# Order of the products in the two passes whose weights are still being split, and the place of the samples' pooling

**Profile.** How to read it: one execution, slowest core, us unless ns; L and a number is a source line. 1 busy time by engine, 2 the same in 40 slices (tenths; PEclk the granted TensorE clock), 3 DMA queues, 4 the chain that set the end, 5 groups by cost and what they waited for, 6 DMA issues and landing times. The chain is left out here.

```text
span 1375.4 us, 18490 instructions
## 1 busy us (share of the span) xinstructions
PE 1293.3 (94%) x6698; PEld 953.9 (69%) x6698; DVE 866.8 (63%) x787; ACT 779.7 (57%) x887; POOL 201.4 (15%) x207
## 2 busy tenths in 40 slices
PE   7999899999999999888999999999999999964998
PEld 4767576674565566556777778877777778853886
DVE  5434411123545667464888888888888888846554
ACT  5434311123445567535777777777778777834453
POOL 3001100000000000001122222222222222110000
PEclk9999899999999999999999999999999999986999
DMA  8756656461111111295799999999999999923552
GB/s 301 266 204 240 221 168 228 156 221 48 46 47 46 47 47 47 100 392 217 290 369 375 381 388 381 376 379 370 374 364 377 376 382 370 350 88 126 200 210 110
DMA packets 63866, 332.66 MB, mean 242 GB/s; under 512 B 12543, under 2 KB 12831, under 8 KB 49838
## 3 DMA queue, kind: packets, MB, share of 16 engines
q1 hardware_dynamic: 45374, 281.29, 52.7%
q0 software_dynamic: 18432, 50.56, 10.1%
HBM read 309.08 MB, written 39.74 MB: 254 GB/s over the span
## 5 line engine op out<-in xcount | busy, mean ns | idle before, releaser
L1336 DVE TENSOR_TENSOR w_lo<-w_gate,w_hi 128x2048 fp32r<-128x2048 f32 x64 | 146.6, 2293 | 32.8 <-ACT w_hi L1332 32.8
L1336 DVE TENSOR_TENSOR w_lo<-w_down,w_hi 128x2048 fp32r<-128x2048 f32 x64 | 146.4, 2287 | 12.4 <-ACT w_hi L1332 12.4
L1134 DVE TENSOR_TENSOR_SCAN keep<-keep 128x512 f32<-128x512 f32 (+3 forms) x96 | 88.6, 964 | 87.9 <-ACT beta L1061 87.9
L1336 DVE TENSOR_TENSOR w_lo<-w_up,w_hi 128x2048 fp32r<-128x2048 f32 x64 | 143.6, 2285 | 0.0
L407 PE MATMUL p_z<-w_in_hi,xT_hi 128*128 128x512 f32 (+1 forms) x288 | 119.7, 415 | 9.5 <-DVE w_in_lo L532 9.5
L1332 ACT ACTIVATE w_hi<-w_down 128x2048 fp32r<-128x2048 f32 x64 | 122.6, 1915 | 0.0
L1332 ACT ACTIVATE w_hi<-w_up 128x2048 fp32r<-128x2048 f32 x64 | 122.4, 1913 | 0.0
L1332 ACT ACTIVATE w_hi<-w_gate 128x2048 fp32r<-128x2048 f32 x62 | 118.5, 1913 | 0.0
L408 PE MATMUL p_z<-w_in_lo,xT_hi 128*128 128x512 f32 (+1 forms) x288 | 114.6, 398 | 0.0
L409 PE MATMUL p_z<-w_in_hi,xT_lo 128*128 128x512 f32 (+1 forms) x288 | 114.4, 397 | 0.0
L1347 PE MATMUL p_g<-w_hi,xeT_hi 128*128 128x512 f32 x256 | 104.1, 407 | 2.5 <-DVE xeT_lo L1555 2.5
(11 more groups left out here) (261 smaller groups left out, 2506.1 us busy)
## 6 DMA issues: line engine op xcount, KB each, us to landing
w_gate<-in_w_experts SPq DMA_DIRECT2D x32, 2048.0 KB, 12.8
w_up<-in_w_experts SPq DMA_DIRECT2D x32, 2048.0 KB, 15.9
w_down<-in_w_experts SPq DMA_DIRECT2D x32, 2048.0 KB, 8.0
v_sb<-in_cache_kT SPq DMA_DIRECT2D x64, 256.0 KB, 6.6
w_in_raw<-in_cache_v SPq DMA_DIRECT2D x64, 256.0 KB, 3.8
xT_raw<-in_xT_all POOLq DMA_DIRECT2D x16, 512.0 KB, 5.5
y_loaded<-expert_rows SPq DMA_DIRECT2D x8, 1024.0 KB, 6.9
x_res<-in_x_all POOLq DMA_DIRECT2D x9, 512.0 KB, 5.4
```

What stands on the lines that cost most here:

```text
L1134: ins = dve.tensor_tensor_scan(out=row, data0=row, data1=row, initial=first, op0=ALU.mult, op1=ALU.bypass)
L1336: dve.tensor_tensor(out=w_lo[slot][:], in0=chunk_of(c, par), in1=w_hi[slot][:], op=ALU.subtract).then_inc(lo_ready, 1)
```

**Old kernel.**

| what | value |
|---|---|
| median of 3 runs (lowest, highest) | 1370.99 us (1369.13, 1376.37) |
| the profiled execution: its own time, its span | 1377.2 us, 1375.4 us |
| TensorE (PE) busy, share of the span | 1293.3 us, 94% |
| mean granted TensorE clock | 0.972 |
| pass 0, first product to first product of pass 1 | 9.51 to 23.12 us |
| pass 9, first product to first product of pass 10 | 137.60 to 152.31 us |
| start of one 128x512 product to the next, clock 1.00 / 0.50 | 0.227 / 0.427 us |
| PE busy, 180 to 260 us | 80.0 of 80.0 us |

**Computes.**

```python
def project(x, g_mix, w_in, g_q, g_k):
    z = rmsnorm(x, g_mix) @ w_in        # (rows x 1024) @ (1024 x 2048) -> q | k | v | u
    ...

def pool_mix(u_ext, n_new, start_pos, w_pool, s_pool):
    # for each of 4 channel groups (windows 2, 4, 8, 16): mean over the window minus the row itself
    ...
    y = jnp.einsum('btgc,gcd->btgd', pooled, w_pool.astype(jnp.float32)).reshape(b, n_new, c)
    return (y * s_pool.astype(jnp.float32)).astype(u_ext.dtype)
```

**Modification.** In passes 0 and 9 (T == 0) all products with the high part of the weights come first, for all eight k, and each waits for the high part alone; then come all products with the low part, with the work of `between` behind them. The samples' pooling moves from k = 3 to k = 6 of pass 10 (T == 1), its map from the end of pass 10 to k = 2 of pass 11 (T == 2).

```diff
                     if rnd == 1 and T > 0:
-                        if k == 3:
+                        if k == (6 if T == 1 else 3):
                             pooling(T - 1)
-                        if k == KD - 1:
+                        if k == 2 and T == 2:
+                            pool_map(0)
+                        if k == KD - 1 and T > 1:
                             pool_map(T - 1)
...
+                    r = rows_of(T)
+                    if T == 0:
+
+                        for k in range(KD):
+                            pe.wait_ge(whi_ready, rnd * KD + k + 1)
+                            for n in range(2):
+                                z, cs = p_z[par][r, n * CHUNK:(n + 1) * CHUNK], slice(n * CHUNK, (n + 1) * CHUNK)
+                                pe.matmul(z, x_hi[par][:, k, r], w_hi[:, k, cs], start=(k == 0), stop=False)
+                                pe.matmul(z, x_lo[par][:, k, r], w_hi[:, k, cs], start=False, stop=False)
+                        for k in range(KD):
+                            pe.wait_ge(wlo_ready, rnd * KD + k + 1)
+                            for n in range(2):
+                                z, cs = p_z[par][r, n * CHUNK:(n + 1) * CHUNK], slice(n * CHUNK, (n + 1) * CHUNK)
+                                ins = pe.matmul(z, x_hi[par][:, k, r], w_lo[:, k, cs], start=False, stop=(k == KD - 1))
+                            if k == KD - 1:
+                                ins.then_inc(z_done, 1)
+                            between(i, k)
+                        continue
                     for k in range(KD):
-                        if T == 0:
-                            pe.wait_ge(wlo_ready, rnd * KD + k + 1)
                         for n in range(2):
-                            r = rows_of(T)
                             z, cs = p_z[par][r, n * CHUNK:(n + 1) * CHUNK], slice(n * CHUNK, (n + 1) * CHUNK)
                             pe.matmul(z, x_hi[par][:, k, r], w_hi[:, k, cs], start=(k == 0), stop=False)
                             pe.matmul(z, x_hi[par][:, k, r], w_lo[:, k, cs], start=False, stop=False)
```

**Forecast.** TensorE was taken as the limit in the input projection, never idle between 180 and 260 us. 10.2 us gained up to the end of pass 10, less 0.8 us in pass 0, gave 9.4 us: 1361.6 us, between 1357 and 1369 us.

**Effect.** The edit hardly moved the run time (-0.2%).

| | before | after |
|---|---|---|
| median of 20 runs (lowest, highest), us | 1374.21 (1369.13, 1379.53) | 1371.27 (1367.79, 1375.48) |
| ratio after / before, 95% interval | | 0.998 (0.997 to 0.9989) |
| profiled execution: time, span, us | 1377.2, 1375.4 | 1368.36, 1366.5 |
| mean granted clock of the profiled execution | 0.972 | 0.974 |

The change gains 2.9 us, 0.2% (interval 1.5 to 4.1 us). So the difference between the two traces can't be taken for what the change does. A second measurement of the same pair gave 1.8 us (interval -0.3 to 4.0 us).

A forecast was written before the change was run, and what follows sets the result against it.

The forecast's parts named there:

- The idle time would shrink from 5.07 to about 1.5 us: Pass 10, ahead of the samples' pooling: TensorE arrives at about 162.1 instead of 158.9 us, idle 1.5 instead of 5.07 us.
- the constants' landing: Ahead of the samples' pooling: the landing hangs on transfer, not on TensorE, and should stay near 163.5 us.
- An idle time that short would leave the clock at 1.00: At the samples' pooling: about 1.5 us idle, like elsewhere, keeps the full clock; pooling 2.9 us instead of 5.76.
- Pass 0 would lose 0.8 us and end at 23.9 us: Pass 0: last high part ends at 19.38 us, then 20 products at 0.227 us; end 23.9 instead of 23.12 us.
- Pass 9 would gain its 0.90 us wait: Pass 9: the 0.90 us wait for the key pages goes, their burst coming behind 40 products instead of 24.
- The map would cost the same in the next pass: The samples' pooling's map moves into the next pass at its old cost.
- The forecast's own alternative: At the samples' pooling: the clock merely falls all the same, about 5 us gained, 1366 us; no separate chance given.

**Why the prediction was wrong.**

The forecast was 9.4 us gained, 1361.6 us; measured were 2.9 us gained and 1371.27 us, above the range of 1357 to 1369 us. The change's main cause of gain is the idle time ahead of the samples' pooling, 5.0 us in two traces of the kernel before and 2.03 and 1.72 us in two traces of the changed one. The main cause of the missing gain is TensorE's clock: it still halves at the pooling, and over all runs it is at half about as long as before (mean granted clock 0.97320 before, 0.97341 after). About 5.8 of the forecast's 9.4 us were to come from the clock (2.9 on the pooling, 2.9 on the 24 products behind it); the runs show 0.3 us, give or take 1.

- **The idle time would shrink from 5.07 to about 1.5 us.** Nearly right: 1.9 us on average, 3.1 us gained where about 3.5 were forecast. The reason was wrong in part: the constants' landing was taken to stay near 163.5 us whatever TensorE does, and it came at 161.31 and 161.43 us. GpSimd issued their loads 0.8 us after pass 10's first product in all eight traces, so their start does hang on TensorE; from there they took 10.9 and 10.8 us before, and 11.9 us in both traces after. Nor were the DMA engines quiet right after the landing at 163.98 us, as the forecast read it: their busy share was 1.00 up to 165.0 us and 0.64 in the next half microsecond.
- **An idle time that short would leave the clock at 1.00.** This is the step that failed. In the first trace after, the clock fell to 0.50 (1.2 GHz) 4 us after the idle time's start, in the middle of the pooling, and stayed there 6.8 us; in a second trace of the same kernel 10.2 us. The argument came from idle times of at most 1.80 us elsewhere in the projection, behind which products of 256 and 512 columns followed. That argument had two holes. A little more idle time can be enough: with the new order of products alone, 2.12 us of idle time ahead of a burst of 256-column products brought the clock down for 3.4 us. And what follows seems to count: 1.80 and 1.74 us ahead of such a burst left the clock at 1.00, but 1.72 us ahead of the pooling halved it in two traces, and with the pooling two steps of k later and no idle time at all the clock still fell right behind it, for 3.4 us. In the first trace of before the clock cost 5.9 us (half of 11.8 busy us at half), and the forecast took nearly all of it for gained. The mean granted clock of all runs rose by only 0.0002 (0.97320 to 0.97341), 0.3 us give or take 1. The Trainium skill (TensorE: Matmul & The Clock Gate, "What's actually happening") says that the monitor behind the clock runs on its own and is not started by the kernel, so that the point of a change differs between runs; the traces agree, with 6.8 and 10.2 us at half in two executions of one kernel. Its section "HAM oscillation — how this bites in real kernels" ties the falls of the kernel described there to waits for DMA; the traces agree for the fall behind the 2.12 us wait, but show another with no wait in front of it, and there the measurement decides.
- **Pass 0 would lose 0.8 us and end at 23.9 us.** The mechanism was right, and the end within 0.2 us: 24.05, 24.03, 23.93, 24.05 and 24.10 us in five traces, set by ScalarE's last high part and the 20 products behind it (in the first trace after they start at 19.43 us and take 4.6). The term was mis-sized because the first trace of before ended pass 0 late, at 23.12 us; two more traces with the old order have 22.54 and 22.59. So the loss is 1.3 us.
- **Pass 9 would gain its 0.90 us wait.** Right: from its first product to that of pass 10 it took 14.7, 14.6 and 14.6 us in three traces with the old order and 13.7 to 13.9 in five with the new one, 0.8 us less; the waits ahead of its burst, 0.90, 0.81 and 0.69 us, are gone.
- **The map would cost the same in the next pass.** Right: 1.05 us for its 8 instructions before and after.

The sum for a usual run: 3.1 (idle) + 0.3 (clock) + 0.8 (pass 9) - 1.3 (pass 0) = 2.9 us, against 2.9 us measured. That the two agree to a tenth is luck: the clock's term alone is uncertain by 1 us, and a second measurement gave 1.8 us (-0.3 to 4.0), and both traces of before that the idle term rests on have the low mean clock of 0.972, which 15 of the 30 runs before have. The same account holds for the variants, within their intervals. With the pooling alone moved: 3.3 + 0.9 = 4.2 against 3.3 measured (interval 1.4 to 5.2). With the order alone: 1.3 - 1.2 + 0.8 - 1.3 = -0.4, against -1.8 (-3.6 to 0.1). With no idle time, the pooling two steps later: 5.0 + 3.4 + 0.8 - 1.3 = 7.9, against 7.6 (4.8 to 10.3). With the idle time kept and 12 of the pooling's 16 instructions left out: 1.9 + 6.8 + 2.3 + 0.8 - 1.3 = 10.5, against 11.3 (7.1 to 15.5). The clock's term is each time the difference of the mean clock of all runs to that of the before runs measured beside them, times 1370 us; the idle times are of one or two traces.

The forecast's own alternative, that the clock falls all the same and 5 us are gained, named the mechanism. Its terms without the clock come to 3.6 us, so it took about 1.4 us of the clock's loss for saved without saying why; over all runs 0.3 us were.

The forecast also started from a median of 3 runs, 1370.99 us; over 20 runs the kernel before takes 1374.21 us. From there the same 9.4 us would have given 1364.8 us.

What stays open: how idle time and the pooling's products share in the fall, and for how long the clock then stays at half. With 3.09 us of idle time and three quarters of the pooling left out the clock fell too, for 3.4 us. Each of these cases is one or two traces, and the waits differ from one execution to the next.

**What to carry to other kernels.**

Here a wait that was cut from 5 to 2 us gained those 3 us, but hardly any of the clock that fell behind it; even with the wait gone the clock still fell for 3.4 us at the slow work that stood there. Look at what follows the wait, not at the wait alone, and don't book the clock's share as gained before a run shows it. When all high parts go first, a pass can't end before the last high part plus everything that now stands behind it. That was a loss where the weights trickle in (1.3 us in pass 0); in pass 9, where TensorE did not wait for weights, it gained 0.8 us, because the burst that waits for the key pages now comes behind more products. Two traces that differ by 9 us can belong to kernels that differ by 3: a mean over all runs, here of the granted clock, tells which part is the change's.

**What the runs showed of the hardware.**

The clock fell to half, for 3.4 us, in a trace where TensorE was busy throughout, 3.6 us after the samples' pooling began. It fell for 3.4 us as well behind a single wait of 2.12 us that had nothing to do with the pooling, while waits of 1.74 and 1.80 us ahead of the same kind of burst left it at full.

The samples' pooling ran there at half the pace of the prompt rows' pooling in the same kernel at the same clock: its 16 instructions, which alternate in pairs between weights of 128 rows and of 8 rows, took 3.2 us (163.68 to 166.90 us in the trace without idle time), while the prompt rows' 16, with 128 rows each, took 1.7 us from their start to the next product (174.80 to 176.50 us), and in passes 11 to 17 the clock stayed at 1.00 around all seven of them. Whether it is the change of rows that makes them slow was not tested. The timeline row of the latter:

```profile
174.80 1.95 PE L354 MATMUL p_a<-band,u 128*128 128x128 f32 x16
```

In pass 0 the products start 0.427 us apart, the spacing of the half clock, until 15.0 us in the first trace before and 16.3 us in the first after, while the granted clock is shown as 1.00 from the start: at the very beginning of these traces the spacing tells the clock, and the granted clock shown does not.
